# A squared-ReLU MLP in seven-product form: two pairs as plain products, and the last pair's squares and stores later

## The edit

The first two up pairs are computed as eight plain block products each, from four forms that are parts of the residual themselves (the first at 1, 2, 3 and a new one, `B12`, in the place of form 4); their outputs go from PSUM through one operation (`plain_out`) to the hidden blocks. The combined forms 5, 6, 7 and 4 are made by VectorE between these, and used first by the third pair. At the turn the last pair's squares come after unit 0, its hidden forms in units 1 and 2, its stores after the loads of unit 1, and all low parts of the first down block are made by VectorE, none by GpSimd. The square of the residual's last eighth moves from GpSimd to ScalarE, and SyncE fetches six up tiles ahead of its first store, not four.

```diff
-    UP = [(0, 1), (0, 2), (1, 1), (1, 2)] + [(m, p) for m in range(2) for p in PRODUCTS[2:]]
-    UP += [(m, p) for m in range(2, PAIRS) for p in PRODUCTS]
+    PLAIN, CUTS = 2, 4
+    B12 = 12
+    PARTS = ("11", "21", "12", "22")
+    PLAIN_STEPS = [(0, "11", 1), (1, "21", 1), (2, "11", 2), (3, "21", 2), (0, "12", B12), (1, "22", B12), (2, "12", 3), (3, "22", 3)]
+    UP = [(m, PLAIN_STEPS[n]) for m in range(PLAIN) for n in range(8)]
+    UP += [(m, p) for m in range(PLAIN, PAIRS) for p in PRODUCTS]
+    FIRST = 8 * PLAIN
...
+    HIGHS, LOWS = (1, 2, B12, 3, 5, 6, 7, 4), (1, 2, B12, 3, 5, 7, 6, 4)
...
+        def plain_source(j):
+            a11, a12, a21, a22 = up_blocks(j // CUTS)
+            return (a11, a21, a12, a22)[j % CUTS]
...
             if b == 0:
-                return STEPS_UP - N + n + 3
+                return STEPS_UP + (-3, -2, -1, 0, 1, 3, 5)[n]
+            if b == 1:
+                return STEPS_UP + (6, 9, 13, 17, 20, 24, 28)[n]
...
-            for t in range(1, 4):
+            for t in range(1, 6):
                 load_up(t)
             for m in range(PAIRS - 1):
                 store(1, m)
                 store(3, m)
-                if m + 2 < PAIRS:
+                if 0 < m < PAIRS - 2:
                     load_up(2 * m + 4)
                     load_up(2 * m + 5)
                 for p in (5, 6, 7, 2, 4):
                     store(p, m)
             m = PAIRS - 1
             load_down(0)
-            store(1, m)
-            for n in range(3):
+            load_form(0, 0)
+            load_form(0, 1)
+            load_down(1)
+            for n in range(2, 5):
                 load_form(0, n)
-            load_down(1)
             load_down(2)
-            store(3, m)
-            for n in range(3, 5):
+            for n in range(5, N):
                 load_form(0, n)
-            for p in (5, 6, 7):
-                store(p, m)
-            load_form(0, 5)
-            store(2, m)
-            load_form(0, 6)
-            store(4, m)
             for n in range(N):
                 load_form(1, n)
             for v in range(UNITS):
...
                         load_form(b + 1, n)
                 if v + 3 < UNITS:
                     load_down(v + 3)
+                if v == 1:
+                    for p in (1, 3, 5, 6, 7, 2, 4):
+                        store(p, m)
...
+            squares[FIRST] = [(1, j) for j in range(4)]
+            squares[STEPS_UP + N] = [(PAIRS - 1, j) for j in range(4)]
...
+            plain_high(0)
             x_high(1)
+            plain_high(1)
+            act.activation(sq[:, 1, :], K.xT[:, KD - 1, :], ACT.Square).then_inc(last_squared, 1)
             x_high(2)
+            plain_high(2)
+            plain_high(3)
+            log_means()
+            x_high(B12)
+            root()
+            x_high(3)
             scale_b11()
+            for j in range(CUTS, 2 * CUTS - 1):
+                plain_high(j)
+            x_high(5)
             x_high(6)
+            plain_high(2 * CUTS - 1)
+            for j in range(4):
+                square(0, j)
+            x_high(7)
+            for i in range(FIRST - SLOTS_UP + 1, STEPS + 1):
...
-            for b in range(BLOCKS):
+            for b in range(1, BLOCKS):
                 for n in ON_POOL:
...
-            last = K.xT[:, KD - 1, :]
-            add(sq[:, 1, :], last, last, ALU.mult, last_squared)
             pool.wait_ge(last_squared, 1)
             add(K.acc[:], K.acc[:], sq[:, 1, :], ALU.add, last_added)
-            pool.wait_ge(raw_in[1], 16)
-            w_sums(0, up_blocks(0), up_sums())
-            pool.wait_ge(wlo_done, 4)
-            w_low(4)
-            x_low(6)
-            behind(4)
-            pool.wait_ge(wlo_done, 6)
-            w_low(6)
-            x_low(7)
-            w_low(7)
-            w_low(8)
+            pool.wait_ge(wlo_done, CUTS)
+            for j in range(CUTS, 2 * CUTS):
+                plain_low(j)
...
+            def plain_out(m, n):
+                part = PARTS[n]
+                bank, b, half = {"11": (X[0], b11, 0), "21": (Y, b21, 0), "12": (Z, b12, 1), "22": (X[1], b22, 1)}[part]
+                dve.wait_ge(done, 8 * m + (3, 4, 7, 8)[n])
+                if m:
+                    dve.wait_ge(out["b" + part], 16 * m)
+                    if part != "12":
+                        dve.wait_ge(formed, 4 * (m - 1) + {"11": 1, "21": 4, "22": 3}[part])
+                dve.scalar_tensor_tensor(out=two(b), in0=read_x(bank), scalar=0.0, in1=two(rstd[:, half * HALF:(half + 1) * HALF]),
+                                         op0=ALU.max, op1=ALU.mult).then_inc(read, 1)
...
+            for n in range(N):
+                for k in range(2):
+                    lows.setdefault(a_at(0, n) + (n < 5), []).append((0, n, k))
...
+            plain_low(0)
             x_low(1)
+            plain_low(1)
             x_low(2)
+            plain_low(2)
+            plain_low(3)
+            x_low(B12)
+            x_low(3)
+            dve.wait_ge(rstd_ready, 1)
+            plain_out(0, 0)
+            plain_out(0, 1)
+            for kt in range(4):
                 t1_t2(kt)
+            plain_out(0, 2)
+            plain_out(0, 3)
             dve.wait_ge(taken, 8)
             for kt in range(4):
+                dve.tensor_tensor(form(7, kt), form(6, kt), form(7, kt), ALU.subtract).then_inc(taken, 1)
+            hidden_forms(0)
+            last_form(0)
+            x_low(5)
+            x_low(7)
+            plain_out(1, 0)
+            plain_out(1, 1)
+            dve.wait_ge(done, 8 + 6)
             for kt in range(4):
+                less(form(4, kt), 2 * kt + 1, 0, form(6, kt))
+            dve.wait_ge(taken, 16)
+            x_low(6)
+            plain_out(1, 2)
+            plain_out(1, 3)
+            hidden_forms(1)
+            last_form(1)
             x_low(4)
...
+                if i == STEPS_UP + N + 4:
+                    hidden_forms(PAIRS - 1)
+                if i == STEPS_UP + 2 * N + 4:
+                    last_form(PAIRS - 1)
...
+            def plain_pair(m):
+                for n, (_, part, form) in enumerate(PLAIN_STEPS):
+                    i = 8 * m + n
+                    bank = {"11": X[0], "21": Y, "12": Z, "22": X[1]}[part]
+                    starts = n in (0, 1, 4, 5)
+                    if starts and m:
+                        pe.wait_ge(read, 4 * (m - 1) + PARTS.index(part) + 1)
+                    if m == 0 and n in (4, 5):
+                        pe.wait_ge(logged, 1 if n == 4 else len(Norm.SUMS))
+                    if m == 0 and n % 2 == 0:
+                        fresh_product(i, bank, form, starts)
+                    else:
+                        wait_weights(i)
+                        product(i, bank, 4, (f_hi[:, place[form]], f_lo[:, place[form]]), starts)
+                    if i == 1:
+                        means()
...
                 if v % GROUPS == 0:
-                    if n in ON_DVE:
-                        pe.wait_ge(alo_dve, 2 * (len(ON_DVE) * b + ON_DVE.index(n) + 1))
+                    if b == 0:
+                        pe.wait_ge(alo_dve, 2 * (n + 1))
+                    elif n in ON_DVE:
+                        pe.wait_ge(alo_dve, 2 * (N + len(ON_DVE) * (b - 1) + ON_DVE.index(n) + 1))
                     else:
-                        pe.wait_ge(alo_pool, len(ON_POOL) * b + ON_POOL.index(n) + 1)
```

More of the change, by code:

```diff
@@ L512, in source, with slot_of_cut @@
                 g += PAIRS
+            g -= PLAIN
             return {1: a11, 2: a12, 6: s2, 5: s1, 7: a21, 3: s2, 4: a22}[p], {6: 4 * g + 2, 5: 4 * g + 1, 7: 4 * g + 3,
                                                                               3: 4 * g + 4}.get(p, 0)
+        def slot_of_cut(j):
+            n = (j + CUTS * PLAIN - STEPS_UP) % SLOTS_UP
+            return [w[:, n, :].rearrange("p (k n) -> p k n", n=P) for w in (w_hi, w_lo)]
         def slot(i):
             if i < STEPS_UP:
-                return [w[:, i % SLOTS_UP, :].rearrange("p (k n) -> p k n", n=P) for w in (w_hi, w_lo)]
+                return slot_of_cut(cut(i))
             k = (i - STEPS_UP) % SLOTS_DOWN
@@ L533, in mean_bank @@
         def mean_bank(c):
-            return Z[:, c, :] if c < 2 else Y[:, 1, 512 - NS:512]
+            return X[1][:, c, :] if c < 2 else Z[:, 0, 0:NS]
         def read_x(bank):
@@ L565, in stored @@
             return out[FORM_OF[p]], 16 * (m + 1)
[L567 to L575, removed]
+        FIRST_FORMS = {1: (0, 0), 2: (1, 0), 3: (1, 1), B12: (0, 1)}
+        place = {**at, B12: at[4]}
+        add_at = {(m, p): step_up[m, p] + 1 for m in range(PLAIN, PAIRS) for p in (2, 7, 3)}
         @block.sync
@@ L650, in _, with plain_high @@
         def _(act):
+            def plain_high(j):
+                if j % CUTS % 2:
+                    act.wait_ge(raw_in[(2 * (j // CUTS) + 1) % 4], 16)
+                elif j >= CUTS:
+                    act.wait_ge(raw_in[2 * (j // CUTS) % 4], 16)
```

(131 more changed lines are left out.)

87 lines of the change are left out of this document (35 added, 52 removed).

## The computation

```python
def rmsnorm(x, w):
    xf = x.astype(jnp.float32)
    y = xf * lax.rsqrt(jnp.mean(xf * xf, axis=-1, keepdims=True) + EPS)
    return (y * w.astype(jnp.float32)).astype(x.dtype)

def sq_relu_mlp(h, w_up, w_down):
    a = jax.nn.relu(h @ w_up)
    return (a * a) @ w_down

    for layer in range(DEPTH):
        ...
        xp = xp + sq_relu_mlp(rmsnorm(xp, norm_mlp[layer]), w_up[layer], w_down[layer])
        xs = xs + sq_relu_mlp(rmsnorm(xs, norm_mlp[layer]), w_up[layer], w_down[layer])
```

## Baseline

| what | value |
|---|---|
| time, median of 3 runs | 3128.95 us (3128.66 to 3139.9) |
| the profiled execution's own time | 3143.2 us |
| its span | 3141.1 us |
| TensorE busy | 2996.0 us (95%) |
| VectorE busy | 1649.5 us (53%) |
| ScalarE busy | 1276.0 us (41%) |
| GpSimd busy | 1721.8 us (55%) |
| DMA | 451.91 MB, mean 144 GB/s |

### Its profile

The page is one execution under the profiler, slowest core; times in us unless marked ns, Lnnn a source line. Parts: engine busy times, 40 slices in busy tenths (PEclk is TensorE's granted clock), DMA queues, the critical chain, the costliest instruction groups (busy, mean ns, idle before and its releaser), DMA issues. The chain is left out here.

```text
span 3141.1 us, 55872 instructions
## 1 busy us (share of the span) xinstructions
PE 2996.0 (95%) x22709; PEld 2774.0 (88%) x22709; DVE 1649.5 (53%) x2232; ACT 1276.0 (41%) x2201; POOL 1721.8 (55%) x1425
## 2 busy tenths in 40 slices
PE   8999998999999889998999999999998899989998
PEld 7998666777777879998999989998897899989998
DVE  4222365556554574446666627724446644566665
ACT  4211435566653343344444442313434334344443
POOL 1212103454441378778999715731124777889994
PEclk9999999999999999999999999999999999999999
DMA  6222205666663134445444134667430444464342
GB/s 221 55 83 76 71 21 183 209 218 220 235 219 105 34 116 143 134 150 195 152 141 147 53 118 151 219 222 279 171 119 26 143 134 150 138 200 139 137 150 78
DMA packets 298126, 451.91 MB, mean 144 GB/s; under 512 B 18544, under 2 KB 195632, under 8 KB 297616
## 3 DMA queue, kind: packets, MB, share of 16 engines
q1 hardware_dynamic: 277152, 357.54, 33.9%
q0 software_dynamic: 20000, 88.64, 8.1%
q10 hardware_dynamic: 720, 2.16, 0.2%
HBM read 318.47 MB, written 129.81 MB: 143 GB/s over the span
## 5 line engine op out<-in xcount | busy, mean ns | idle before, releaser
L112 PE MATMUL mlp_X<-mlp_f_hi,mlp_w_hi 128*128 128x272 f32 x1984 | 573.7, 289 | 18.0 <-DVE mlp_f_lo L940 14.6
L113 PE MATMUL mlp_X<-mlp_f_lo,mlp_w_hi 128*128 128x272 f32 x1984 | 573.5, 289 | 0.0
L114 PE MATMUL mlp_X<-mlp_f_hi,mlp_w_lo 128*128 128x272 f32 x1984 | 572.5, 289 | 0.0
L778 POOL TENSOR_TENSOR mlp_w_lo<-mlp_raw,mlp_w_hi 128x256 fp32r<-128x256 f32 (+1 forms) x348 | 341.7, 988 | 130.3 <-ACT mlp_w_hi L668 130.3
L112 PEld LDWEIGHTS mlp_X<-mlp_f_hi,mlp_w_hi 128*128 128x128 f32 x1984 | 374.6, 189 | 20.8 <-issue 13.9
L113 PEld LDWEIGHTS mlp_X<-mlp_f_lo,mlp_w_hi 128*128 128x128 f32 x1984 | 375.1, 189 | 0.0
L114 PEld LDWEIGHTS mlp_X<-mlp_f_hi,mlp_w_lo 128*128 128x128 f32 x1984 | 374.6, 189 | 0.0
L778 POOL TENSOR_TENSOR mlp_w_lo<-mlp_sums,mlp_w_hi 128x256 fp32r<-128x256 f32 (+1 forms) x286 | 317.4, 1110 | 22.8 <-DVE mlp_w_lo L866 14.8
L112 PE MATMUL mlp_Z<-mlp_f_hi,mlp_w_hi 128*128 128x272 f32 x992 | 287.0, 289 | 7.7 <-ACT mlp_ev L710 4.1
L113 PE MATMUL mlp_Z<-mlp_f_lo,mlp_w_hi 128*128 128x272 f32 x992 | 287.3, 290 | 0.0
L114 PE MATMUL mlp_Z<-mlp_f_hi,mlp_w_lo 128*128 128x272 f32 x992 | 286.9, 289 | 0.0
(11 more groups left out here) (583 smaller groups left out, 7670.5 us busy)
## 6 DMA issues: line engine op xcount, KB each, us to landing
hidden<-mlp_ev SPq DMA_DIRECT2D x224, 272.0 KB, 2.3
mlp_f_lo_plain<-hidden SPq DMA_DIRECT2D x112, 544.0 KB, 5.5
mlp_raw<-in_w_down SPq DMA_DIRECT2D x64, 512.0 KB
mlp_raw<-in_w_up SPq DMA_DIRECT2D x48, 512.0 KB
projections<-odd_zout SPq DMA_DIRECT2D x24, 544.0 KB, 4.2
forms<-gla_f SPq DMA_DIRECT2D x20, 544.0 KB, 2.7
residual<-xT SPq DMA_DIRECT2D x2, 4352.0 KB, 14.9
projections<-even_zout SPq DMA_DIRECT2D x16, 544.0 KB
```

The lines of the kernel that those rows point to most:

```text
L112: pe.matmul(out, w_hi, x_hi, start=first, stop=False, skip_group_check=onto)
L113: pe.matmul(out, w_hi, x_lo, start=False, stop=False, skip_group_check=onto)
L114: return pe.matmul(out, w_lo, x_hi, start=False, stop=last, skip_group_check=onto)
L778: pool.tensor_tensor(to, x, y, op).then_inc(done_by, 1)
```

## A guess before measuring

TensorE was taken as starved at the MLP's start and turn, the limit elsewhere. About 12 us at the start and 8 at the turn per layer, 40 us for two, gave 3128.95 - 40 = 3089 us, range 3070 to 3112.

## On the chip

Change in run time: -1.7%.

The kernel takes 3078.23 us (median of 4 runs, 3075.28 to 3082.53) against 3129.51 us (4 runs) for the kernel before: a ratio of 0.9833, 95% interval 0.9813 to 0.9853. The profiled execution after took 3076.06 us, with a span of 3074.3 us.

The account below looks back on a forecast made before the run.

Parts of the forecast that it names:

- the term for the start: MLP stage's first steps: 19.6 us lost, less 6.0 for extra products and 2 of remaining stalls, about 12 us gained per layer.
- TensorE starves at the start and the turn: At the MLP's first steps and its turn from up to down product TensorE is starved; elsewhere it is the limit.
- The two additional products: Two plain pairs cost sixteen products instead of fourteen, 3.0 us each: 6.0 us more per layer.
- the 2 us left: At the start, about 2 us of stalls remain, as plain products nearly keep TensorE going while VectorE makes combined forms.
- The price of a low part: At the start, one low part of a form takes VectorE 1437 ns, so four take 5.7 us.
- The turn's 8 us per layer: Turn from up to down product: 7.3 us lost after 1445; with the smaller gap at 1435, about 8 us gained per layer.
- the prediction's own list: At the turn: loads before stores, VectorE and ScalarE freed of the last pair's squares and forms, low parts taken from GpSimd.
- The way to the other side: VectorE 20 us per layer late for combined forms, deferred stores delaying down weights 5 us: about 3150 us; slower had 0.05.

## Afterwards

### Why the prediction was right, and where it was off

The change made the kernel 51 us faster, 3129.51 to 3078.23 us, because at the start of each MLP TensorE no longer waits for VectorE: in the first 60 us 449 matmuls ran instead of 229, and its waits for VectorE over the first 115 us of the first MLP fell from 12.0 to 1.3 us, the longest of them, 8.4 us, gone. The time that TensorE lost there against its full rate, in waits and at a lower clock, fell from 34.9 to 9.3 us in the first MLP and from 35.4 to 9.3 us in the second; 6.0 us per layer of that paid for the two additional products.

Two causes share this, and runs showed both. The first is the order: with the combined forms 5 and 6 alone put ahead of the second plain form, the same work cost 9.3 us more per layer and the kernel took 3094.10 us. The second is that GpSimd has almost nothing to do there: with 22 needless additions on it, the start lost 12.9 us more per layer and the kernel took 3103.77 us. Both together brought 20.7 of the 25.9 us back, at 3122.24 us; the other 5 us were not isolated.

Point by point:

- The forecast of faster, with 3089 us and a range of 3070 to 3112 us, held; the gain was larger than the sum by 11 us. That it came so near is partly luck: the term for the start was 8 us per layer too small, that for the turn 4 us too large.
- That TensorE starves at the start and the turn and is the limit elsewhere: right. Before, the 251 us between start and turn lost 0.5 us.
- The two additional products at 6.0 us per layer: this follows from the pace of 0.125 us a matmul, which the trace after keeps.
- The gain at the start, 19.6 us lost before, 2 us left after, 12 us net: this term was too small by 8 us per layer. The loss before was read from 30 us alone (where the rows add up to 82 matmuls, not 83), and it was 35 us over the whole start. And the 2 us left were too few: 9.3 us stayed, some 4 us in the first 20 us of the stage and 5 us where the third pair begins, the first on combined forms. The net was 19.6 and 20.1 us.
- The price of a low part, 1437 ns, was taken as that of the operation. It was a mean over operations with GpSimd at work beside them and without. Alone, four of them take 2.87 us, 0.72 us each; over the start after, the mean is 889 ns. The trace before had both prices, 8.17 us for four beside GpSimd and 2.86 us for the next four in a pause of GpSimd. That GpSimd would fall silent there, and what that gives VectorE, was not in the prediction at all.
- The turn's 8 us per layer: too large. It won 3.6 and 5.2 us; with the turn alone put back the kernel took 3089.31 us, 11 us more (8 us when each is held against the kernel before on its own occasion). Two things in the prediction's own list were costs as well as gains. The low parts taken from GpSimd went to VectorE, which then needs 2.45 us for each product of the first unit where TensorE needs 1.5 us; this is read from the trace and was not isolated by a run. And the last pair's forms, moved out of the turn, came in one piece of 4.8 us in the second down unit, 3.01 us of it a single operation beside one of GpSimd, and held up an addition on which TensorE waited. With these operations spread over several units, and the last one clear of the store that it must wait for, the turn lost 7 us instead of 12, and the kernel took 3072.18 us.
- The way to the other side, VectorE 20 us late for its combined forms, is what happens in small when GpSimd interferes; with GpSimd quiet VectorE did 60 operations in the first 60 us where it had done 47. Deferred stores did not hold back the down weights: at the turn after, every wait of TensorE was for VectorE.

### What to carry to other kernels

When an engine must prepare operands at the start of a stage, begin with products that need the least preparation, even at the price of a few more products: here 12 us of additional matmuls in the two layers bought back 52 us of lost time, per layer 9.3 us of it by the order and 12.9 us by GpSimd's silence. Before the price of an operation is taken from a profile, look at what its neighbours did meanwhile, and at single operations beside the mean: the same operation cost 0.72 us alone and 2.04 us beside GpSimd. Work deferred from a crowded place must be put back in pieces shorter than the slack of the engine that waits, and not ahead of a wait of its own, or it comes back as a gap.

### What was not expected of the hardware

VectorE's operation on 128x544 with two large inputs in SBUF took 0.72 us alone, 1.75 us beside GpSimd's additions (four in 6.98 us), and 2.04 us beside GpSimd's work in the kernel before (four in 8.17 us), while one of the same size with an input in PSUM stayed at 0.71 us. GpSimd paid too: a needless addition of 128x512 took 1.04 us at the least, and 1.48 us on average in a chain of ten beside VectorE (14.78 us). How far the two slow each other was not foreseen, though the trace of before had it: the next four operations behind those 8.17 us, in a pause of GpSimd, took 2.86 us.
